# A streaming encoder layer with 32 experts: warm-up matmuls, a chunkwise latent projection, a reordered SwiGLU product, smaller last weight pieces and a final norm read from PSUM

## What was changed

TensorE runs eight 128-column matmuls on a tile of ones before the first projection. The weights of `rest` come in three pieces, and its four output banks are filled together, chunk by chunk, instead of one after the other. VectorE forms gate times sigmoid before it waits for up, so that a clip and one product are left behind up. The loads of the last up half and of both last down halves are cut into pieces of 1 MB, and the last projections wait for each piece by itself; the order of the 2 MB loads before them stays. The residual `h` is added into the `y` banks by identity matmuls, one tile ahead of each of the last two experts. The final RMSNorm reads the `y` banks in PSUM in halves of 512 columns, and the output is stored in four pieces.

```diff
...
+REST_PARTS = (slice(0, 2), slice(2, 4), slice(4, 8))
+WARMING = 8
...
+        junk3 = v3(slots, 4, SLOT, 2 * D)
         zg, sig, act_rows = [work[:, 4352 + 512 * k:4864 + 512 * k] for k in range(3)]
-        zu = prod = act_rows
+        zu, swish = act_rows, sig
...
-            load("w_rest", w_rest, A["w_rest"])
+            for k, cs in enumerate(REST_PARTS):
+                load(f"w_rest{k}", w_rest[:, cs, :], A["w_rest"][:, cs, :])
...
+            def between(g, p, e, e_down, up_whole=True):
+                gate_pieces(g, p, e)
+                down_pieces(g + 1, e_down)
+                if up_whole:
+                    up_pieces(g, p, e)
+                else:
+                    refill(up_used, g + 1, load_up, 0, p, e)
+            with sp.Fori(EARLY, BETWEEN - 1) as pair:
                 for p in range(2):
                     g = 2 * pair + p
-                    gate_pieces(g, p, (g + 2) & (E - 1))
-                    down_pieces(g + 1, (g + 1) & (E - 1))
-                    up_pieces(g, p, (g + 2) & (E - 1))
+                    between(g, p, (g + 2) & (E - 1), (g + 1) & (E - 1))
+            for g in (2 * BETWEEN - 2, 2 * BETWEEN - 1):
+                between(g, g % 2, g + 2, g + 1, up_whole=g % 2 == 0)
             sp.wait_ge(rounds_ready, 1)
...
             with sp.Fori(BETWEEN, more_pairs) as pair:
                 for p in range(2):
                     g = 2 * pair + p
+                    refill(up_full, g, load_up, 1, 1 - p, (g + 1) & (E - 1))
                     down_pieces(g + 1, (g + 1) & (E - 1))
                     gate_pieces(g, p, (g + 2) & (E - 1))
-                    up_pieces(g, p, (g + 2) & (E - 1))
-            down_pieces(2 * more_pairs + 1, E - 1)
+                    refill(up_used, g + 1, load_up, 0, p, (g + 2) & (E - 1))
+            sp.wait_ge(up_full, 2 * more_pairs)
+            sp.nop(nofuse=True)
+            for i in range(2):
+                sp.dma_start(w_up[1][1][:, 2 * i:2 * i + 2, :].rearrange("p c n -> p (c n)"),
+                             w_gu[E - 1, 1, 1, :, 2 * i * D:(2 * i + 2) * D]).then_inc(last_up[i], 16)
+            for k, used in ((0, down_used), (1, down_full)):
+                sp.wait_ge(used, 2 * more_pairs + 1)
+                sp.nop(nofuse=True)
+                for i in range(2):
+                    sp.dma_start(w_down[k][:, 2 * i:2 * i + 2, :].rearrange("p c n -> p (c n)"),
+                                 w_dn[E - 1, k, :, 2 * i * D:(2 * i + 2) * D]).then_inc(last_down[k][i], 16)
             load("g_final", gfin, A["g_final"].partition_broadcast(P))
-            for t in range(TT):
-                sp.wait_ge(out_ready, t + 1)
-                sp.dma_start(out.rearrange("b (t p) d -> p (b t) d", p=P)[:, t, :], xn_v[:, t, :]).then_inc(stored, 16)
-            sp.wait_ge(stored, 16 * TT)
+            for i in range(4):
+                t, at = i // 2, slice(i % 2 * 512, i % 2 * 512 + 512)
+                sp.wait_ge(out_ready, i + 1)
+                sp.dma_start(out.rearrange("b (t p) d -> p (b t) d", p=P)[:, t, at], xn_v[:, t, at]).then_inc(stored, 16)
+            sp.wait_ge(stored, 16 * 4)
...
+            pe.wait_ge(ones_ready, 1)
+            for _ in range(WARMING):
+                nc.tensor.matmul(bank[7][:, 0:P], ones, ones, start=True, stop=True)
             b_v = [wait_bank(pe, "v", t) for t in range(TT)]
...
-            pe.wait_ge(loaded["w_rest"], 16)
-            for t in range(TT):
-                for n in range(2):
-                    b = wait_bank(pe, "rest", 2 * t + n)
-                    product("rest", 2 * t + n, contract(b[:, 0:340], [aT_v[:, c, t * P:(t + 1) * P] for c in range(DC)],
-                                                        [w_rest[:, c, n * 340:(n + 1) * 340] for c in range(DC)]))
+            b_rest = [wait_bank(pe, "rest", i) for i in range(4)]
+            for c in range(DC):
+                for k, cs in enumerate(REST_PARTS):
+                    if c == cs.start:
+                        pe.wait_ge(loaded[f"w_rest{k}"], 16)
+                for i in range(4):
+                    t, n = i // 2, i % 2
+                    mm = nc.tensor.matmul(b_rest[i][:, 0:340], aT_v[:, c, t * P:(t + 1) * P],
+                                          w_rest[:, c, n * 340:(n + 1) * 340], start=(c == 0), stop=(c == DC - 1))
+                    if c == DC - 1:
+                        mm.then_inc(fill_sem("rest", i), 1)
...
+                step = DC // len(arrived)
                 for c in range(DC):
-                    if c % (DC // 2) == 0:
-                        pe.wait_ge(arrived[c // (DC // 2)], count[c // (DC // 2)])
+                    if c % step == 0:
+                        pe.wait_ge(arrived[c // step], count[c // step])
...
+            def add_residual(t):
+                for n in range(2):
+                    nc.tensor.matmul(bank[Y_BANK[2 * t + n]][:, :], ident, h_v[:, t, n * 512:(n + 1) * 512],
+                                     start=False, stop=False, skip_group_check=True)
...
-                projection(p, bank_b, w_up[p], up_loaded[p], (by_pair, by_pair), up_used, up_full)
+                if last:
+                    arrived, counts = [up_loaded[1][0]] * 2 + last_up, (by_pair, by_pair, 16, 16)
+                else:
+                    arrived, counts = up_loaded[p], (by_pair, by_pair)
+                projection(p, bank_b, w_up[p], arrived, counts, up_used, up_full)
...
-                half_rows(bank_d, lambda c: actT[:, c % 4, c // 4, :], w_down, down_loaded, (by_expert, by_expert),
-                          down_used, down_full)
+                arrived, counts = (last_down[0] + last_down[1], (16,) * 4) if last else (down_loaded, (by_expert, by_expert))
+                half_rows(bank_d, lambda c: actT[:, c % 4, c // 4, :], w_down, arrived, counts, down_used, down_full)
...
+            add_residual(0)
             expert(more_pairs, 0)
+            add_residual(1)
             expert(more_pairs, 1, last=True)
...
+                dve.wait_ge(sig_ready, g + 1)
+                chain(V.tensor_tensor(swish, zg, sig, ALU.mult))
                 dve.wait_ge(up_full, g + 1)
                 chain(V.tensor_scalar(zu, bank[B_BANK][:, :], LIMIT, -LIMIT, ALU.min, ALU.max))
-                chain(V.scalar_tensor_tensor(out=prod, in0=zu, scalar=1.0, in1=zg, op0=ALU.add, op1=ALU.mult))
-                dve.wait_ge(sig_ready, g + 1)
-                V.tensor_tensor(act_rows, prod, sig, ALU.mult).then_inc(act_ready, 1)
+                V.scalar_tensor_tensor(out=act_rows, in0=zu, scalar=1.0, in1=swish, op0=ALU.add, op1=ALU.mult).then_inc(act_ready, 1)
...
-                dve.wait_ge(y_done, t + 1)
-                for n in range(2):
-                    hs = h_v[:, t, n * 512:(n + 1) * 512]
-                    last = V.tensor_tensor(hs, bank[Y_BANK[2 * t + n]][:, :], hs, ALU.add)
-                last.then_inc(residual3, 1)
             dve.wait_ge(loaded["g_final"], 16)
             for t in range(TT):
-                dve.wait_ge(sumsq["h3"], t + 1)
                 one_t = slice(t, t + 1)
-                V.tensor_scalar(rms[:, one_t], ssq[:, one_t], 1.0 / D, EPS, ALU.mult, ALU.add).then_inc(meansq["h3"], 1)
+                dve.wait_ge(sumsq["h3"], 2 * t + 1)
+                link(V.tensor_scalar(h3_part[:, one_t], h3_ssq[:, 2 * t:2 * t + 1], 1.0 / D, EPS, ALU.mult, ALU.add))
+                dve.wait_ge(sumsq["h3"], 2 * t + 2)
+                V.scalar_tensor_tensor(out=rms[:, one_t], in0=h3_ssq[:, 2 * t + 1:2 * t + 2], scalar=1.0 / D,
+                                       in1=h3_part[:, one_t], op0=ALU.mult, op1=ALU.add).then_inc(meansq["h3"], 1)
                 dve.wait_ge(rooted["h3"], t + 1)
                 link(V.reciprocal(rstd[:, one_t], rms[:, one_t]))
-                V.scalar_tensor_tensor(out=xn_v[:, t, :], in0=h_v[:, t, :], scalar=rstd[:, one_t], in1=gfin,
-                                       op0=ALU.mult, op1=ALU.mult).then_inc(out_ready, 1)
+                for n in range(2):
+                    at = slice(n * 512, n * 512 + 512)
+                    V.scalar_tensor_tensor(out=xn_v[:, t, at], in0=bank[Y_BANK[2 * t + n]][:, :], scalar=rstd[:, one_t],
+                                           in1=gfin[:, at], op0=ALU.mult, op1=ALU.mult).then_inc(out_ready, 1)
...
-                act.wait_ge(residual3, t + 1)
-                square("h3", h_v, t)
+                act.wait_ge(y_done, t + 1)
+                for n in range(2):
+                    i = 2 * t + n
+                    A_(junk3[:, i, :], bank[Y_BANK[i]][:, :], ACT.Square, accum_out=h3_ssq[:, i:i + 1]).then_inc(sumsq["h3"], 1)
                 act.wait_ge(meansq["h3"], t + 1)
...
```

More of the change, by code:

```diff
@@ L251, in layer_kernel @@
         mx, nmx, den, rden = [v3(small, 3, 16 + 6 * k, 6) for k in range(4)]
+        h3_ssq, h3_part = st(86, 4), st(90)
         topv = v3(small, TT, 40, 16)
@@ L288, in layer_kernel @@
         drained = [sem(f"drained{i}") for i in range(BANKS)]
```

(14 more changed lines are left out.)

## The program it belongs to

```python
def moe_ffn(a, w_router, b_router, w_gate_up, b_gate_up, w_down, b_down):
    ...
    for e in range(N_EXPERTS):                     # 32 experts, D_EXPERT = D_MODEL = 1024
        gu = t @ w_gate_up[e] + b_gate_up[e]
        gate = jnp.minimum(gu[:, :D_EXPERT], SWIGLU_LIMIT)
        up = jnp.clip(gu[:, D_EXPERT:], -SWIGLU_LIMIT, SWIGLU_LIMIT)
        act = gate * jax.nn.sigmoid(SWIGLU_ALPHA * gate) * (up + 1.0)
        y = y + gates[:, e:e + 1] * (act @ w_down[e] + b_down[e])
    ...

def reference(x, mem, ...):
    ...
    for l in range(DEPTH):                         # DEPTH = 1, x is (1, 256, 1024) float32
        h = h + parallel_mixer(rmsnorm(h, g_mix[l]), w_in[l], ...)   # proj = a @ w_in, split into
                                                   # fq, fk, fv, f_logit, q_lat, kv_lat, k_rope
        h = h + memory_cross_attention(rmsnorm(h, g_mem_q[l]), rmsnorm(mem, g_mem_kv[l]), ...)
        h = h + moe_ffn(rmsnorm(h, g_ffn[l]), ...)
    return rmsnorm(h, g_final)
```

## Baseline

| | |
|---|---|
| time, median of 3 runs | 1152.53 us (1148.75 to 1154.4) |
| time of the profiled execution | 1147.54 us |
| its span | 1145.8 us |
| TensorE matmul busy | 1096.2 us (96%) |
| VectorE busy | 244.3 us (21%) |
| ScalarE busy | 167.9 us (15%) |
| read from HBM | 432.66 MB, 379 GB/s over the span |

### One profiled run, no edit

The page is one execution under the profiler, slowest core; times in us unless marked ns, Lnnn a source line. Parts: engine busy times, 40 slices in busy tenths (PEclk is TensorE's granted clock), DMA queues, the critical chain, the costliest instruction groups (busy, mean ns, idle before and its releaser), DMA issues.

```text
span 1145.8 us, 13277 instructions
## 1 busy us (share of the span) xinstructions
PE 1096.2 (96%) x5246; PEld 479.9 (42%) x5246; DVE 244.3 (21%) x643; ACT 167.9 (15%) x345; POOL 4.1 (0%) x11
## 2 busy tenths in 40 slices
PE   8999998999999999999999999999999999999986
PEld 4878746634343434343434343434343333333421
DVE  1236623321111111111121111212121212121102
ACT  1315503210101101010101010101010101010101
POOL 0000100000000000000000000000000000000000
PEclk9999999999999999999999999999999999999998
DMA  9456148489999999999999999999999999999995
GB/s 371 169 220 256 57 176 339 180 320 429 429 428 428 427 427 430 430 430 427 426 429 430 430 429 427 426 430 429 429 428 427 428 430 428 429 429 427 428 427 213
DMA packets 32021, 434.01 MB, mean 379 GB/s; under 512 B 3808, under 2 KB 4192, under 8 KB 6272
## 3 DMA queue, kind: packets, MB, share of 16 engines
q1 hardware_dynamic: 31424, 431.63, 89.3%
q10 hardware_dynamic: 576, 2.10, 0.5%
HBM read 432.66 MB, written 1.05 MB: 379 GB/s over the span
## 4 chain that ended last, share of the span: by engine, by line
PE 78%; DMA 13%; DVE 6%; issue 1%; SPq 1%; ACT 0%; DVEq 0%; ACTq 0%
PE bank L811 49%; PE bank L493 11%; DMA mid<-in_w_gate_up 8%; PE bank L800 4%; PE bank L824 4%; DMA xm<-in_w_gate_up 4%; PE bank L792 2%; DVE work L1328 2%; DVE work L1325 2%; DVE work L1326 2%; PE bank L904 2%; DMA slots<-in_w_rest 1%; PE bank L482 1%; PE bank L694 1%; PE bank L683 1%
## 5 line engine op out<-in xcount | busy, mean ns | idle before, releaser
L811 PE MATMUL bank<-slots,work 128*64 128x512 f32 x2016 | 447.7, 596 | 6.3 <-DMA slots<-in_w_gate_up 6.1
L811 PEld LDWEIGHTS bank<-slots,work 128*64 128x64 f32 x2016 | 141.2, 137 | 294.8 <-issue 277.1
L1316 DVE TENSOR_SCALAR work<-bank 128x512 f32<-128x512 f32 x32 | 22.1, 692 | 485.3 <-PE bank L811 481.7
L811 PE MATMUL bank<-mid,work 128*64 128x512 f32 x512 | 113.5, 593 | 2.3 <-DMA mid<-in_w_gate_up 2.3
L1325 DVE TENSOR_SCALAR work<-bank 128x512 f32<-128x512 f32 x32 | 22.1, 692 | 227.5 <-PE bank L811 227.5
L824 PE MATMUL bank<-work 64*128 64x512 f32 x256 | 67.9, 628 | 0.7 <-ACT work L1547 0.7
L811 PEld LDWEIGHTS bank<-mid,work 128*64 128x64 f32 x512 | 36.3, 137 | 76.7 <-issue 69.7
L800 PE MATMUL bank<-work,aug 128*64 128x512 f32 x256 | 66.6, 599 | 0.0
L811 PE MATMUL bank<-xm,work 128*64 128x512 f32 x256 | 57.7, 593 | 1.2 <-DMA xm<-in_w_gate_up 1.2
L792 PE MATMUL bank<-work,hres 128*128 128x128 f32 x480 | 58.5, 275 | 0.0
L811 PE MATMUL bank<-gains_late,work 128*64 128x512 f32 x256 | 57.7, 593 | 0.4 <-DMA gains_late<-in_w_gate_up 0.4
(11 more groups left out here) (202 smaller groups left out, 684.3 us busy)
## 6 DMA issues: line engine op xcount, KB each, us to landing
slots<-in_w_gate_up SPq DMA_DIRECT2D x64, 2048.0 KB, 24.4
slots<-in_w_down SPq DMA_DIRECT2D x64, 2048.0 KB, 17.6
mid<-in_w_gate_up SPq DMA_DIRECT2D x32, 2048.0 KB, 25.1
xm<-in_w_gate_up SPq DMA_DIRECT2D x16, 2048.0 KB, 28.5
gains_late<-in_w_gate_up SPq DMA_DIRECT2D x16, 2048.0 KB, 24.2
slots<-in_w_qk SPq DMA_DIRECT2D x1, 4096.0 KB, 26.0
slots<-in_w_mem_kv SPq DMA_DIRECT2D x1, 4096.0 KB, 14.4
slots<-in_w_o SPq DMA_DIRECT2D x1, 4096.0 KB, 22.5
```

The lines of the kernel that those rows point to most:

```text
L811: mm = nc.tensor.matmul(b[64 * n:64 * n + 64, :], lhsT(c), w[c // 4][:, c % 4, n * 512:(n + 1) * 512], start=(first and c == 0), stop=(c = ...
L1316: V.tensor_scalar(zg, bank[A_BANK][:, :], LIMIT, None, ALU.min).then_inc(gate_ready, 1)
```

## Expected

The DMA stream was taken as the bound from about 256 us to the last weight piece. Gains of 2.6 + 0.3 + 1.2 + 0.7 + 1.1 = 5.9 us from 1152.53 gave 1146.6 us, range 1141.5 to 1150.5.

## Timing with the edit

New time over old: 0.9951, so close to no change.

Six executions of the changed kernel gave a median of 1144.18 us (1142.53 to 1148.57), six of the kernel before 1149.09 us (1147.68 to 1154.4). The ratio is 0.9951 with a 95% interval of 0.9932 to 0.997: faster by 0.5%. The ratio compares means. Timed again later in twelve executions, the same kernel gave a median of 1146.57 us beside 1149.07 us for the kernel before, and a ratio of 0.9971 (0.9955 to 0.9987). The two sets put the gain at 0.5% and at 0.3%, and their intervals overlap. The profiled execution took 1144.19 us with a span of 1142.4 us, against 1147.54 and 1145.8 before.

A forecast was written before the change was run, and what follows sets the result against it.

The forecast's parts named there:

- the stream bounds the middle: From about 256 us to the last weight piece the DMA stream, busy throughout at 428 GB/s, is the bound.
- Work saved inside the loop: In the expert loop, under the full DMA stream: claimed to return nothing by itself.
- The head: Ahead of the expert loop: faster v and rest on TensorE start the stream 2.6 us earlier.
- rest no longer waiting for the whole of its weights: Rest projection ahead of the loop: TensorE's wait of 0.39 us for the whole of w_rest goes.
- warm-up term: Projection v: its first twelve matmul records, 7.70 us, would need 5.2 at the fast pace; 2.2 us counted.
- the shorter VectorE chain at the hole in the stream: Where the stream has a hole while TensorE frees buffers: the shorter VectorE chain may give 0.3 us more.
- The tail: Behind the stream's last bytes: savings of 1.2, 0.7 and 1.1 us, 3.0 us in all.
- Last up piece in two parts: Last up projection: a wait of 1.24 us, then 3.65 of work; only 1.8 would follow the last bytes, 1.2 saved.
- One product taken from behind up: Chain behind the up projection: one VectorE product leaves it, 0.7 us saved.
- Residual and norm: Kernel's end: four residual adds, 2.48 us, go; ScalarE's squares wait for TensorE; 1.1 us net with the smaller last store.
- The residual matmuls: On TensorE near the end: four records of 0.43, 1.7 us, eat part of the idle time before.

## Looking back

### Why the prediction was right, and where a step of it missed

The changed kernel was 0.3 to 0.5% faster (ratio 0.9951, interval 0.9932 to 0.997; timed again 0.9971, 0.9955 to 0.9987). The forecast was a gain of 5.9 us, 0.5%, to 1146.6 us; medians of 1144.18 and 1146.57 us were measured, both in its range. The main cause is two gains at the two ends of one full DMA stream. Ahead of it, the loop's first down refill was issued 2.0 to 2.5 us earlier (250.0 and 250.5 against 252.5 us, with the loss by the clock taken off). Behind it, from that issue to the end the kernel took 888.5 and 889.0 us instead of 891.6, which is 2.6 to 3.1 us.

How close the time came is in part luck. The 5.9 us were taken off 1152.53 us, the median of three executions; with three more it was 1149.09, and 5.9 less than that is 1143.2. The gain itself came out smaller: 5.6 and 3.3 us by the two ratios.

**That the stream bounds the middle: right.** From 262 to 1100 us the DMA engines were busy throughout at 428 GB/s in every trace. With only the work ahead of the loop changed (warm-up and chunkwise rest), the kernel still needed 891.4 us from its first down issue to the end, the kernel before 891.6: what is won or lost ahead of that issue passes to the end unchanged. Work saved inside the loop returned nothing, as said: between 262 and 1100 us the reordered product cut TensorE's waits for VectorE behind up from 16.2 us in 30 waits to 2.7 in 15, and its waits for DMA grew from 7.8 to 19.3 us. The waits for VectorE, before and after (us in total, times, longest us):

```profile
PE bank L904 <- DVE work L1328: 16.2, 30, 0.9
PE bank L949 <- DVE work L1375: 2.7, 15, 0.2
```

The window of the changed kernel (us, TensorE busy, granted clock, DMA share, GB/s):

```profile
262.00:1100.00 838.00, 815.94 (x3984) 1.00 1.01 428
```

The Trainium skill, page "DMA: Bandwidth & Descriptors", section "Bandwidth", gives 425 GB/s for a transfer of 16 MB, 97% of the peak; the trace agrees, with 428 GB/s over 2 MB pieces queued behind each other.

**The head: right in kind, a term too large.** The prediction counted 2.6 us ahead of the loop: 2.2 for warm-up matmuls that bring the fast pace forward (records of `v` of 0.43 us instead of 0.85), and 0.4 for rest no longer waiting for the whole of its weights. The first refill of the loop came 1.84 us earlier. The step that missed is the size of the warm-up term. The 16.29 us of `v` had been read as clock alone, but a floor by data lay beneath: the second chunk of x arrives at 6.8 to 7.3 us, and `v` gets no further until 7.3 to 7.8. The 28 records of 0.43 us behind that point let rest start at 19.4 to 19.9 us in all five traces with a warm-up, whether the records of the first chunk were fast (with warm-up and chunkwise rest added alone they were, from about 5.4 us on) or still slow (in the changed kernel's own trace).

What the warm-up is worth depends on when the pace rises without it. In the three traces without one `v` started at 4.7 to 4.8 us and became fast at about 7.7, 9.0 and 9.5 us. With everything but the warm-up kept, it was the earliest of these, and rest started at 20.0 us, only 0.3 us behind the changed kernel; the one trace may be a lucky one. By the end of `v`, 19.6 to 20.1 us with a warm-up and 20.2 to 21.1 without, it is worth 0.1 to 1.5 us, less than the 2.2 counted. The rest of the gain is the chunkwise rest: whole, its weights landed at 21.4 us in the kernel before, so that no faster `v` could have brought rest forward.

Part of the 2.0 to 2.5 us is chance: the kernel without warm-up and chunkwise rest, but with all the other changes, was itself 0.5 us ahead of the kernel before at the down issue (251.9 against 252.5 us, the clock's loss taken off), and against it these two are worth 1.4 to 1.9 us.

The Trainium skill, page "TensorE: Matmul & The Clock Gate", Part 1, says that the moment of the rise varies by 0.5 us either way from run to run, because it depends on when the first matmul lands. The traces agree that it varies, by more: 7.7 to 9.5 us with starts of `v` only 0.1 us apart.

**What was left out: TensorE at half clock late in the chain.** A further 0.3 us had been counted for the shorter VectorE chain at the hole in the stream near 253 us. From the first refill to the down issue, the clock's loss taken off, it took 21.2 us in both kernels with the old product and 21.0 to 21.1 in the six with the new one, so that is 0.1 us. The hole's size follows the granted clock instead: it was 0.50, the level of 1.2 GHz, for 3.4 us before 262 us in the kernel before, for 6.8 in the changed one and for 13.7 in the same kernel profiled again. Up to there TensorE is the chain, so half of that time is lost for good, 1.7, 3.4 and 6.8 us. After 262 us the stream hides it: in three traces the granted clock fell to 0.50 for 3.4 us near 694 us, and the DMA engines kept moving 424 to 433 GB/s. That is why the first pair of traces shows a head gain of 1.84 us shrunk to 0.27 at the first down issue, and why warm-up and chunkwise rest alone, with 17.1 us at half clock in their trace, showed no clear gain (ratio 0.9991, interval 0.9973 to 1.001) although the work to that point was 2.1 us shorter.

In the executions with the highest mean clock, 0.996 and above, the median is 1147.5 us before (15 of them) and 1143.75 us after (9), 3.7 us apart. This comparison is rough, as the mean also counts the time behind the last matmul, where the clock falls too (0.70 over the last 10.8 us before, 0.84 over the last 7.4 after).

The prediction put the spread of 5.6 us between its three executions down to the rate of the stream. That was wrong as well: from 262 to 1100 us the stream moved 428 GB/s in all eight traces, and the time of the kernel before follows its granted clock, from 1154.5 us at 0.990 to 1146.8 at 0.996.

No run shows that the change causes the stretches: the mean granted clock was 0.9938 with a warm-up and 0.9938 without, over 46 and 74 executions, though it was lower, 0.9921, in the twelve with warm-up and chunkwise rest alone, beside 0.9934 for the kernel before. What starts them stays open. In the changed kernel TensorE was busy in all of the 14 us around one of them, and the clock fell at 245.7 us, among matmuls over 32 partitions:

```profile
244.00:258.00 14.00, 14.00 (x47) 0.76 0.79 315
```

The timeline there (start, length):

```profile
244.69 2.83 PE L903 MATMUL bank<-work 32*128 32x512 f32 x4
```

The Trainium skill, page "TensorE: Matmul & The Clock Gate", Part 1, lists the lower clock as the state at the start and after idling. Here the trace doesn't agree: 14.00 us busy of 14.00, and the clock fell all the same; the measurement decides.

**The tail: right, nearly in size.** 3.0 us were counted behind the stream. From the down issue to the end, the changed kernel took 2.6 and 3.1 us less than the kernel before in its two traces, and in all four traces with the whole new tail it was 2.0 to 3.1 us less than in the two with the old one.

- Last up piece in two parts, counted 1.2: with whole pieces of 2 MB put back TensorE waited 1.24 us again, and the stretch to the end was 890.3 us instead of 888.5 to 889.4, 0.9 to 1.8 more.
- One product taken from behind up, counted 0.7: three VectorE operations of 0.69 us became two, and TensorE's wait for them fell from 0.82 to 0.16 us. It was not undone by itself; this is read from the traces.
- Residual and norm, counted 1.1: with both and the two large stores put back, it took 21.6 us instead of 20.45 from the first matmul behind the last up projection to the end, which is 1.1.
- The residual matmuls were counted as 1.7 us, four records of 0.43. They are eight records, two lots of 1.98 us, one ahead of each of the last two experts. They were said to eat idle time, and they do more than that: in the changed kernel TensorE waited for no weight piece between 1090.25 us and the end of the up projection. With the old residual the end of up came 0.3 to 1.3 us earlier after the down issue (867.7 against 868.1 to 869.0 us). So the residual matmuls pay back some or all of the 1.1 us, and a net gain of the new residual and norm is not shown: 889.3 us to the end without them, 888.5 to 889.4 with them.

The Trainium skill, page "DMA: Bandwidth & Descriptors", section "Bandwidth", gives 341 GB/s for a transfer of 1 MB, 78% of the peak. The queued pieces here don't show such a loss. The rows are windows of the changed kernel (us, TensorE busy, granted clock, DMA share, GB/s) in which the 1 MB pieces move:

```profile
1115.00:1120.00 5.00, 5.00 (x24) 1.00 1.02 426
...
1122.00:1124.00 2.00, 1.84 (x12) 1.00 1.01 422
```

### To carry to other kernels

Where one full stream sets the middle, add up only what starts it earlier and what follows its last bytes, and read each end down to the next floor: a warm-up is worth no more than the arrival of the second piece of data allows (7.1 us here), and it brings the next product forward only if that product's own weights are there. Cutting the last piece of a stream is cheap and pays by the work that follows its last half (0.9 to 1.8 us here). Before two executions are compared at the level of half a per cent, compare their granted clock up to the point where the stream takes over.

### What the runs showed of the hardware that was not expected

On one core, with TensorE at most 0.05 us idle in 14 us, the granted clock fell to 0.50 near 250 us in all eight traces. In three it also fell near 142 us, in two near 226 and in three near 694. The total before 262 us was between 3.4 and 17.1 us.

In 120 timed executions the mean granted clock ran from 0.990 to 0.997, and the time of the kernel before with it from 1154.5 to 1146.8 us. What sets it off was not found. The rows show what ran before: near 250 us two groups of matmuls over 32 partitions, in every trace, in the changed kernel from 242.19 us on with the fall at 245.7; near 142 us matmuls of one column and waits of 0.5 to 0.9 us; near 226 us matmuls of 32 and 128 columns and a wait of 0.85 us; near 694 us a wait of 2.0 us for a down piece. The same rows stand in traces in which the clock did not fall at these last three places, and none of them was taken out to see.
